# Second norm of a two-block transformer kernel: work shared between ScalarE and VectorE, own buffer, new order; residual sum on GpSimd

**Profile.** One profiled execution on the slowest core, in us unless ns is written; L12 is line 12 of the kernel. 1 busy time (PEld: TensorE's weight loads), 2 busy tenths in 40 slices (PEclk: granted clock), 3 DMA queues, 4 the chain that ended last, 5 costly groups with the idle time before them and its releaser, 6 DMA issues.

```text
span 2450.0 us, 28906 instructions
## 1 busy us (share of the span) xinstructions
PE 2425.9 (99%) x11249; PEld 1996.4 (81%) x11249; DVE 1764.9 (72%) x2343; ACT 1131.0 (46%) x1501; POOL 87.8 (4%) x131
## 2 busy tenths in 40 slices
PE   9999999999999999999999999999999999999998
PEld 7888888888888888888888888777788888888886
DVE  5688868888898888788877857656777655555555
ACT  5344444444454554455743433656544433444443
POOL 2000000000000000000010000000000000000000
PEclk9999999999999999999999999999999999999999
DMA  8888776666687668877985746445788866666663
GB/s 300 252 270 270 241 215 193 194 188 191 192 272 259 209 213 299 287 245 267 308 265 174 254 136 220 128 151 194 265 266 259 249 208 191 195 188 190 193 191 121
DMA packets 276916, 545.41 MB, mean 223 GB/s; under 512 B 18359, under 2 KB 23661, under 8 KB 275372
## 3 DMA queue, kind: packets, MB, share of 16 engines
q1 hardware_dynamic: 270476, 515.11, 66.7%
q0 software_dynamic: 6016, 26.36, 3.5%
q10 hardware_dynamic: 288, 2.10, 0.3%
HBM read 537.30 MB, written 9.35 MB: 223 GB/s over the span
## 4 chain that ended last, share of the span: by engine, by line
PE 93%; DVE 3%; issue 1%; ACT 1%; DMA 1%; POOL 0%; SPq 0%; ACTq 0%; POOLq 0%; DVEq 0%
PE pb L2040 89%; PE pb L2044 3%; DVE wlo L1351 1%; DVE acc L1372 1%; DMA raw<-in_w_in 0%; ACT sg L1060 0%; ACT whi L906 0%; DMA ctn<-in_ctx 0%; POOL rs L666 0%; DVE x L1700 0%; ACT x2p L1231 0%; DVE hcl L1662 0%; DVE x L1428 0%; DVE sm L1872 0%; DVE gq_kv L1744 0%
## 5 line engine op out<-in xcount | busy, mean ns | idle before, releaser
L906 ACT ACTIVATE whi<-raw 128x1024 fp32r<-128x1024 f32 (+1 forms) x791 | 828.3, 1049 | 1136.8 <-PE pb L2040 1062.1
L1351 DVE TENSOR_TENSOR wlo<-raw,whi 128x1024 fp32r<-128x1024 f32 (+1 forms) x791 | 952.0, 1210 | 456.4 <-ACT whi L906 453.8
L2040 PE MATMUL pb<-whi,xh 128*128 128x512 f32 (+1 forms) x1184 | 465.1, 393 | 1.0 <-DVE xl L1475 1.0
L2040 PE MATMUL pb<-whi,xl 128*128 128x512 f32 (+1 forms) x1184 | 458.3, 387 | 0.0
L2040 PE MATMUL pb<-wlo,xh 128*128 128x512 f32 (+1 forms) x1184 | 457.6, 386 | 0.0
L1372 DVE SCALAR_TENSOR_TENSOR acc<-raw,silc,acc 128x512 f32<-128x512 f32 x480 | 344.1, 747 | 7.4 <-DMA raw<-in_w_ada 2.2
L2040 PE MATMUL pb<-whi,fh 128*128 128x512 f32 x704 | 277.8, 395 | 5.8 <-issue 2.2
L2040 PE MATMUL pb<-whi,fl 128*128 128x512 f32 x704 | 275.4, 391 | 0.0
L2040 PE MATMUL pb<-wlo,fh 128*128 128x512 f32 x704 | 275.2, 391 | 0.0
L2040 PEld LDWEIGHTS pb<-whi,xh 128*128 128x128 f32 x1184 | 222.6, 188 | 46.9 <-issue 2.7
L2040 PEld LDWEIGHTS pb<-whi,xl 128*128 128x128 f32 x1184 | 222.4, 188 | 46.1
(11 more groups left out here) (414 smaller groups left out, 2777.3 us busy)
## 6 DMA issues: line engine op xcount, KB each, us to landing
raw<-in_w_in SPq DMA_DIRECT2D x375, 512.0 KB, 4.6
raw<-in_w_ada SPq DMA_DIRECT2D x192, 512.0 KB, 4.8
raw<-in_ffn_wg SPq DMA_DIRECT2D x88, 512.0 KB, 4.5
raw<-in_ffn_wu SPq DMA_DIRECT2D x88, 512.0 KB, 4.4
raw<-in_ffn_wd SPq DMA_DIRECT2D x88, 512.0 KB, 3.8
raw<-in_w_branch SPq DMA_DIRECT2D x64, 512.0 KB, 3.9
raw<-in_w_out SPq DMA_DIRECT2D x64, 512.0 KB, 4.5
scr_band<-scr_row POOLq DMA_DIRECT2D x1, 3072.0 KB, 13.1
```

What stands on the lines that cost most here:

```text
L906: return eng.activation(dst, src, ACT.Copy)
L1351: tt(wlo[:, u, a:b, 0:n], raw[:, l % NRAW, a:b, 0:n], f32(whi[:, u, a:b, 0:n]), ALU.subtract) \
L2040: return eng.matmul(dst, l, r, start=start, stop=stop)
```

**Timings so far.**

| what | value |
|---|---|
| time, median of 3 | 2449.68 us |
| the profiled execution's own time | 2451.8 us |
| its span | 2450.0 us |
| TensorE matmul (PE) busy | 2425.9 us (99%) |
| TensorE weight load (PEld) busy | 1996.4 us (81%) |
| VectorE (DVE) busy | 1764.9 us (72%) |
| ScalarE (ACT) busy | 1131.0 us (46%) |
| GpSimd (POOL) busy | 87.8 us (4%) |
| chain that ended last | PE 93%, DVE 3%, issue 1%, ACT 1%, DMA 1% |

**Reference program.**

```python
def rms_norm(x, g):
    xf = x.astype(jnp.float32)
    y = xf * lax.rsqrt(jnp.mean(xf * xf, axis=-1, keepdims=True) + EPS)
    return y.astype(x.dtype) * g

def swiglu(h, wg, wu, wd):
    return (jax.nn.silu(h @ wg) * (h @ wu)) @ wd

# second_block, from the mixer's output o_l on (o_l holds the product with w_out)
        x = x + gt_a * o_l
        h = rms_norm(x, g_ffn[l]) * (1.0 + sc_f) + sh_f
        x = x + gt_f * swiglu(h, ffn_wg[l], ffn_wu[l], ffn_wd[l])
...
    return rms_norm(x, g_final)
```

**Patch.** Strips p0 to p3 are no longer copied by ScalarE: VectorE multiplies them by the gate while it empties PSUM, into `x2p`. GpSimd adds `x2p` to the residual `x2`. Strips o0 to o3 then need two VectorE steps (gate times PSUM, add to `x2`) where there were three. All four quarters of the gate row have their own place in `gta`.

In the second norm the quarters get a buffer of their own, `gn`, two for each token block, in place of the shared `sg`. VectorE scales quarter 0 and makes the affine step of quarters 0 and 2; ScalarE scales quarters 1 to 3 and makes the affine step of 1 and 3. TensorE transposes quarter 0 between the two subs of a beat, and the quarters come in the order in which the subs of fg0 use them: (0,0), (0,1), (1,0), (1,1), then quarters 2 and 3 of both blocks. The gains `acx` are computed four beats earlier. The evacuation of (o3, tb 1) and some weight splits are placed by hand within the norm.

```diff
-        gta = at("gta", oSW, [128, 2, 512])
+        gta = at("gta", oSW, [128, 4, 512])
+        gn = at("gn", oFY + 8 * KB, [128, 4, 512])
...
             strip(f"p{n}", WO2[:, n * 512:(n + 1) * 512], range(8), 512, sto, XT,
-                  ("copy", lambda tb, n=n: x2p[:, tb, n * 512:(n + 1) * 512], (("acc", "uq1", 1),)),
+                  ("part", n),
...
# GpSimd
+                for n in range(4):
+                    for tb in (1, 0):
+                        W.wait_ge("x2", tb)
+                        W.wait_ge("ev", f"p{n}", tb)
+                        d = x2[:, tb, n * 512:(n + 1) * 512]
+                        eng.tensor_tensor(d, d, x2p[:, tb, n * 512:(n + 1) * 512], ALU.add) \
+                            .then_inc(*M.inc(S("x2_sum"), "x2p", n, tb))
...
# ScalarE, norm2
                 yield from until(e)
-                scale(0)
-                quarter(0, 0)
-                quarter(0, 1)
+                scale(0, 1)
+                scale(0, 2)
+                high_rows(0, 0)
+                scale(0, 3)
                 yield from until(e + 1)
-                quarter(0, 2)
-                quarter(0, 3)
+                shift(0, 1)
+                high_rows(0, 1)
+                evacuate(by_name["o3"], 1)
+                for j in split_at[e + 1]:
+                    hi(j)
                 yield from until(e + 2)
-                scale(1)
-                for h in range(2):
-                    yield from until(e + 3 + h)
-                    quarter(1, 2 * h)
-                    quarter(1, 2 * h + 1)
+                for n in range(1, 4):
+                    scale(1, n)
+                high_rows(1, 0)
+                yield from until(e + 3)
+                shift(1, 1)
+                high_rows(1, 1)
+                yield from until(e + 4)
+                for tb in XT:
+                    high_rows(tb, 2)
+                for tb in XT:
+                    shift(tb, 3)
+                    high_rows(tb, 3)
...
# VectorE, evacuation of an o strip
-                    ev(tt(g, x2p[:, tb, k * 512:(k + 1) * 512], ps, ALU.add), "ev0")
                     W.wait_ge("gta", k)
+                    ev(tt(g, gta[:, k, :], ps, ALU.mult), "ev0")
                     W.wait_ge("ev0", s.name, tb)
-                    ev(tt(g, gta[:, k % 2, :], g, ALU.mult), "ev1")
-                    W.wait_ge("ev1", s.name, tb)
-                    W.wait_ge("x2")
+                    W.wait_ge("x2p", k, tb)
                     ev(tt(d, d, g, ALU.add))
+                elif kind == "part":
...
+                    ev(tt(x2p[:, tb, k * 512:(k + 1) * 512], gta[:, k, :], ps, ALU.mult))
...
# VectorE, norm2
+                def scale(tb):
+                    W.wait_ge("rstd", "rms2", tb)
+                    ts(x2p[:, tb, 0:512], x2[:, tb, 0:512], rs[:, 18 + tb:19 + tb], None, ALU.mult) \
+                        .then_inc(*M.inc(S("scaled_dve"), "x2s", tb, 0))
+
+                def shift(tb, q):
+                    W.wait_ge("h2T", tb, q)
+                    for k in range(4):
+                        cs, kt = slice(128 * k, 128 * k + 128), 4 * q + k
+                        ins = ts(gn[:, 2 * tb + q % 2, cs], side("h2T", tb, q)[:, cs], acx[:, 0, kt:kt + 1],
+                                 mod[:, 4, kt:kt + 1], ALU.mult, ALU.add)
+                    ins.then_inc(*M.inc(S("h2_shift"), "h2t", tb, q))
...
                 yield from until(e)
+                scale(0)
+                lo(split_at[e][0])
+                W.wait_ge("acf")
+                shift(0, 0)
+                yield from until(e + 1)
+                low_quarter(0, 0)
+                evacuate(by_name["o3"], 1)
+                lo(split_at[e][1])
+                low_quarter(0, 1)
+                power_in(1)
+                lo(split_at[e + 1][0])
+                yield from until(e + 2)
+                scale(1)
+                shift(1, 0)
+                lo(split_at[e + 1][1])
+                yield from until(e + 3)
+                low_quarter(1, 0)
+                low_quarter(1, 1)
+                shift(0, 2)
+                yield from until(e + 4)
+                low_quarter(0, 2)
+                shift(1, 2)
+                low_quarter(1, 2)
+                yield from until(e + 5)
                 for tb in XT:
+                    low_quarter(tb, 3)
...
# TensorE
+            def h2_quarter(tb, q, last):
+                ps = take(("h2T", tb, q), ("h2t", tb, q), last)
+                W.wait_ge("x2s", tb, q)
+                for k in range(4):
+                    kt = 4 * q + k
+                    ins = tr(ps[:, k * 128:(k + 1) * 128], x2p[:, tb, kt * 128:(kt + 1) * 128])
+                ins.then_inc(*M.inc(S("side"), "h2T", tb, q))
...
-                for u in units[i] if 0 < i < NSUB else ():
+                for n, u in enumerate(units[i] if 0 < i < NSUB else ()):
                     sub(*u)
+                    if n == 0 and i == E["o3"]:
+                        h2_quarter(0, 0, i + 1)
+                    elif n == 0 and i == E["o3"] + 2:
+                        h2_quarter(1, 0, i + 1)
```

More of the change, by code:

```diff
@@ L584, in program @@
         B["gT"] = [ada_beat[11] + 8, ada_beat[23] + 8]
-        B["gta"] = [E["p0"] + 2, E["p0"] + 2, E["o0"] + 2, E["o1"] + 2]
+        B["gta"] = B["ot"][7] + 2
         GAP = dict(na=5, gq=4, ml=3)
@@ L842, in out2 @@
             def out2():
+                yield from until(E["p0"] + 2)
+                W.wait_ge("acc", "dfv", 3)
+                W.wait_ge("scr_x1", 1)
+                eng.dma_start(x2[:, 1, :], scr_x1[:, 1, :]).then_inc(*M.inc(S("x2_in1"), "x2", 1, by=16))
                 yield from until(E["o0"])
                 W.wait_ge("pv", "ml", 3)
-                W.wait_ge("scr_x1", 1)
-                eng.dma_start(x2[:, :, :], scr_x1).then_inc(*M.inc(S("x2_in"), "x2", by=16))
+                eng.dma_start(x2[:, 0, :], scr_x1[:, 0, :]).then_inc(*M.inc(S("x2_in0"), "x2", 0, by=16))
+                for n in range(4):
[5 more added lines that the diff above has]
+                            .then_inc(*M.inc(S("x2_sum"), "x2p", n, tb))
             def gates():
@@ L854, in gates @@
                     if r == 0:
+                        yield from until(B["gta"])
+                        W.wait_ge("gate", 0)
+                        W.wait_ge("oTl", 7)
                         for n in range(4):
[L856 to L863, removed]
+                            eng.dma_start(gta[:, n, :], scr_gate[0, n * 512:(n + 1) * 512].partition_broadcast(128)) \
+                                .then_inc(*M.inc(S(f"gta_in{n}"), "gta", n, by=16))
                     else:
@@ L866, in gates @@
                         W.wait_ge("gate", 1)
-                        W.wait_ge("h2T", 1, 3)
+                        W.wait_ge("h2l", 1, 3)
                         eng.dma_start(gtf[:, :, :].rearrange("p a b -> p (a b)"), scr_gate[1].partition_broadcast(128)) \
@@ L1224, in norm2, with scale @@
                 e = E["o3"]
-                def scale(tb):
+                def scale(tb, n):
+                    ks = slice(n * 512, n * 512 + 512)
                     W.wait_ge("rstd", "rms2", tb)
[L1228 to L1232, removed]
@@ L1234, in quarter @@
-                def quarter(tb, q):
-                    g = sg[:, q % 2, :]
+                    eng.activation(x2p[:, tb, ks], x2[:, tb, ks], ACT.Copy, scale=rs[:, 18 + tb:19 + tb]) \
+                        .then_inc(*M.inc(S("scaled"), "x2s", tb, n))
+                def shift(tb, q):
                     W.wait_ge("acf")
-                    W.wait_ge("ev", "o3", int((tb, q) > (0, 0)))
-                    if (tb, q) >= (0, 2):
-                        W.wait_ge("h2l", *divmod(4 * tb + q - 2, 4))
+                    if q >= 2:
+                        W.wait_ge("h2l", tb, q - 2)
@@ L1240, in quarter, with high_rows @@
                     W.wait_ge("h2T", tb, q)
-                    affine(g, side("h2T", tb, q)[:, :], ("h2t", tb, q), 4 * q, acx[:, 0, :], mod[:, 4, :])
+                    affine(gn[:, 2 * tb + q % 2, :], side("h2T", tb, q)[:, :], ("h2t", tb, q), 4 * q, acx[:, 0, :],
+                           mod[:, 4, :])
+                def high_rows(tb, q):
                     W.wait_ge("acc", "o3", 1)
                     W.wait_ge("h2t", tb, q)
-                    copy(fh[:, 4 * q:4 * q + 4, tb * 128:(tb + 1) * 128], g.rearrange("p (k c) -> p k c", k=4)) \
+                    copy(fh[:, 4 * q:4 * q + 4, tb * 128:(tb + 1) * 128],
+                         gn[:, 2 * tb + q % 2, :].rearrange("p (k c) -> p k c", k=4)) \
@@ L1319, in act @@
                         late = s.evac[0] in ("out2", "down") and s.evac[-1] < 3
-                        if closed[s.name, tb] == i - 1 - late:
+                        if closed[s.name, tb] == i - 1 - late and (s.name, tb) != ("o3", 1):
                             evacuate(s, tb)
-                for j in split_at.get(i, ()):
+                for j in split_at.get(i, ()) if i != E["o3"] + 1 else ():
```

(58 more changed lines are left out.)

**Forecast.** The prediction took ScalarE and hand-overs to bound the second-norm stretch: 7.41 us idle plus about 2.7 us of lowered clock, some 10 us. Taking 7 us of these as returning, it predicted 2442.8 us, range 2439 to 2447.5.

**After the run.** The edit hardly moved the run time (-0.3%).

The changed kernel takes 2441.96 us (median of 7 runs, 2439.59 to 2445.18) where the kernel before took 2449.68 us (7 runs, 2446.38 to 2450.73). The ratio is 0.997, with a 95% interval of 0.9961 to 0.998: 7.7 us less. The profiled execution after took 2443.22 us, with a span of 2441.3 us.

A forecast was written before the change was run, and what follows sets the result against it.

The forecast's parts named there:

- The bound: Around the second norm, where TensorE waits: ScalarE and hand-overs bind; some 10 us of idle time and lowered clock can return.
- the lowered clock: In the 32 us at the second norm: mean granted clock 0.89 over 24.6 busy us, about 2.7 us lost.
- 7 of 10: Second norm: of some 10 us that can come back, 7 us were taken as returning.
- The pause ahead of block 0: TensorE's 2.16 us wait before the first FFN matmul: should nearly vanish.
- Ahead of block 1: TensorE's second gap: 1 to 2 us stay, as square sums, GpSimd's root and VectorE's scaling still follow each other.
- The late weight split: In the second norm: weight splitting comes late, and TensorE waits 1.53 us before 1723.06.
- The output strips and GpSimd's sums: Output strips: VectorE's steps only move earlier, GpSimd's additions are off the path; last evacuation loses about 0.7 us.
- the four affine quarters: Second norm: four of eight affine quarters, 5.9 us, move from ScalarE to VectorE, which has room.
- two scalings: Second norm: two of eight scalings, 1.3 us, move from ScalarE to VectorE.
- the order of the quarters: Second norm: quarters used later move behind the blocks needed first; no size given.
- a gain of its own: TensorE's clock in the second norm: should not fall with short gaps, so 2 to 2.7 us return.
- The strongest way to be slower: VectorE's blocking waits in the norm hold back weight splitting, TensorE stalls longer: 2453 us; chance of slower 0.05.

**Why the prediction was right, and where its weights were wrong.**

The prediction said 2442.8 us, 2439 to 2447.5; measured were 2441.96 us.

The bound was right. TensorE fills the span, and only what it loses around the second norm can come back: its idle time of 7.41 us there and the lowered clock. The clock was counted as about 2.7 us, the missing 0.11 times the 24.6 busy us. This term was too small: the mean is one over the whole time of a window, and summed over windows of 5 us it gives 3.4. The matmuls bear it out. Behind the two pauses 7 and 9 of them in a row started every 0.43 us or so instead of every 0.23, some 3 us together. After the change 2.79 us of idle time were left and no lowered clock in the profile, so 8.0 of some 10.8 us came back, where 7 of 10 had been assumed. The stretch from the emptying of the last output strip (block 0) to the first transposes of the FFN's hidden rows became 8.9 us shorter; for the last 0.9 us no run shows a cause.

The waits came out close to the sum. The pause ahead of block 0 was to nearly vanish: it went from 2.16 to 0.87 us. Ahead of block 1, 1 to 2 us were to stay: 1.85 us did (0.48 and 1.37). The reason given for them was only in part right. The square sums and GpSimd's root of block 1 were done at 1699.63 us, while TensorE was still busy; what it then waited for was the scaling, which stood behind a weight split on VectorE, and the affine step, copy and subtraction of the first quarter, the last behind another split. The late weight split ahead of block 0's third quarter, 1.53 us, is gone. The output strips and GpSimd's sums were said to be off the path: with them alone the kernel took 2448.54 us against 2449.01, with an interval that holds no difference, and with the new norm alone it took 2443.51 us.

The cause was weighted wrongly. The prediction called the stretch bound by ScalarE and named first, with prices, the four affine quarters (5.9 us) and two scalings (1.3 us) that leave ScalarE; the order of the quarters came after them, without a price. With all of these steps back on ScalarE the kernel still took 2442.83 us, 0.9 us above the whole change, with overlapping ranges. In one pair of profiles the stretch was 2.9 us longer, so the division may be worth something, but not most of the gain. An affine quarter is hardly shorter on the other engine: 1.36 us on VectorE, 1.48 on ScalarE. ScalarE's 28.3 busy us out of 32 were read as a shortage of ScalarE; with 29.6 busy us in the same window TensorE got 28.9 us of work instead of 24.6. What held it up was for the most part the order in ScalarE's queue.

The main cause of the outcome is that ScalarE and VectorE now take the quarters in the order in which the matmuls use them, together with the transposes between the matmul blocks, the buffer of the norm's own and the placement by hand. ScalarE runs its program strictly in order, and before the change quarters 2 and 3 of block 0, with their copies 4.1 us, stood ahead of block 1's scaling although TensorE used them 7 us after block 1's first quarter. Put back ahead of block 1, with all else but the division of work as changed, they cost 4.2 us: 2447.07 us against 2442.83, with no run of one kernel in the range of the other. The order by itself, on the kernel before, shortened the stretch by 3.9 us, yet the kernel took 2447.23 us, 1.9 us less, which its interval does not quite separate from nothing: pauses of 2.15 and 2.60 us, which the other parts shorten, are still there. So order and the other parts need each other: about 2 us each alone, and 6.2 us together (2449.01 to 2442.83, with ScalarE keeping its steps). How much each of those other parts (buffer, interleaving, placement) brings was not taken apart. The Trainium skill, "TensorE: Matmul & The Clock Gate", section "Architectural detail: the array is 16× 32×32, not 1× 128×128", says the queues of ScalarE and VectorE are strictly first in, first out; the chain of before, which runs through ScalarE's instructions one after the other for 20 us, agrees.

The clock was counted as a gain of its own, 2 to 2.7 us, beside the waits, as it should not fall with short gaps. Here a step is only half right. It did stay at 1.00 in the norm in the profile after, but short gaps do not ensure it: in the same execution, in the attention part, it fell behind a wait of 1.11 us. And with the pauses of the kernel before filled by idle products, the matmuls of block 0 ran at full clock (0.39 instead of 0.63 us), and the kernel took 2449.21 us against 2449.01: the next wait grew from 1.43 to 2.82 us, and behind that one the clock fell. As long as another engine's chain sets the pace, what the clock gives back in front of it turns into waiting. It counts only once that chain is shorter.

The strongest way to be slower, waits of VectorE that hold back the weight splits, didn't come: in the profile after, TensorE waits for no weight split anywhere in the norm. It is rather the splits that hold back the norm, as told above.

That the forecast came within 0.9 us of the median is partly luck: the clock term was too small, the sum leaves 0.9 us unexplained, and the runs of the changed kernel alone spread over 5.6 us.

**What to carry to other kernels.**

When an engine off the bottleneck is almost full in the stretch where the bottleneck waits, look first at what it does there that nobody needs yet. Putting that behind the urgent work was worth 4.2 us here by the times of whole runs (2447.07 against 2442.83), giving steps to another engine 0.9 (2442.83 against 2441.96, not clear of the scatter); single profiles of the stretch, 3.0 and 2.9 us, do not rank the two. Follow the chain of waits back from the late instruction and ask of each piece when its result is used. And count a lowered clock as a gain only where TensorE itself sets the pace.

**What the runs showed of the hardware.**

The clock of TensorE can fall, or not, behind the same wait of the same instructions. In the attention part, 110 us before the norm and the same in all kernels, TensorE waits 1.11 us for ScalarE. In the kernel before and after the matmuls that follow took 0.63 us, in the profile of the changed kernel with all the norm's steps back on ScalarE 0.39. Of the eight profiles taken, the clock fell there in five. The windows 1575 to 1580 us and 1580 to 1585 us of before, then of that variant:

```profile
1575.00:1580.00 5.00, 4.63 (x11) 2.74 (x12) 4.39 (x10) 3.20 (x8) 0.00 (x0) 0.50 0.65 207
1580.00:1585.00 5.00, 5.00 (x20) 3.38 (x19) 3.55 (x8) 1.54 (x2) 0.00 (x0) 0.82 0.37 99
```

```profile
1575.00:1580.00 5.00, 4.85 (x23) 3.36 (x24) 4.89 (x10) 3.25 (x9) 0.00 (x0) 1.00 0.76 283
1580.00:1585.00 5.00, 5.00 (x26) 3.48 (x26) 4.90 (x10) 2.61 (x7) 0.00 (x0) 1.00 0.38 110
```

Clock 0.50 is the 1.2 GHz level. The two kernels come to (o3, block 0) at 1687.90 and 1684.89 us, 3.0 us apart. That is of the size of the scatter within each kernel (2439.59 to 2445.18 us for the whole change), so it can be a good part of that scatter, and single times, and even medians, blur differences of 1 or 2 us here. In the norm, likewise, the clock stayed up behind a wait of 2.15 us in one profile (the kernel before with only the order of the quarters changed) and fell behind 2.07, 2.11 and 2.16 us in others. The Trainium skill, "TensorE: Matmul & The Clock Gate", section "What's actually happening", says that the gate follows how busy the array has recently been and knows two states; the levels seen agree, and the filled pause, behind which the clock stayed up, does too.

GpSimd's sums slowed VectorE. The timeline of VectorE and GpSimd in after:

```profile
1660.80 13.67 POOL L856 TENSOR_TENSOR x<-x,x2p 128x512 f32<-128x512 f32 x7 [3.68 <-DMA x<-scr_x]
```

```profile
1664.82 0.68 DVE L1459 TENSOR_TENSOR sg<-gta,pb 128x512 f32<-128x512 f32 x1
...
1666.52 4.56 DVE L1370 TENSOR_TENSOR wlo<-raw,whi 128x1024 fp32r<-128x1024 f32 x2
...
1671.61 3.94 DVE L1370 TENSOR_TENSOR wlo<-raw,whi 128x1024 fp32r<-128x1024 f32 x2
```

Two weight splits, both inputs in SBUF, took 4.56 and 3.94 us while GpSimd added, where two of them take 2.35 us otherwise; the product with one input in PSUM kept its 0.68 us. TensorE lost nothing by it: from 1650 to 1693 us it was busy all 43.00 us. The Trainium skill, "GPSIMD Engine Reference", section "1. Specifications", names the contention of GpSimd with VectorE instructions that read two SBUF inputs; this trace agrees.
